# Attention inside a hybrid decoder step: score-buffer placement found by search, the first key head's query blocks in descending order, loads in parts

## What was changed

The first key head runs its query blocks from 15 down to 0; the second from 0 up, with block 8 taken out and put last. A unit's place in the ring is searched among edges of its predecessors, with the oldest possible last unit that it overlaps. Two units are waiting instead of one wherever i is under 8 (before: for the first unit and for 0 < i < 6). Where the ring's overlap does not demand the products at once, a unit's value products are cut in two halves, with the scores of two heads of the next unit between them. Keys and values are loaded in four groups instead of two, in a new order at the start; those of the second key head follow as the descending units free them. The mLSTM loads of a tile and the later weights (`load_first`) are cut in parts and pinned to heads.

```diff
-MIX_UNITS = [(kv, i) for kv in range(KV) for i in range(NB)]
+MIX_UNITS = [(0, i) for i in range(NB - 1, -1, -1)] + [(1, i) for i in range(NB) if i != NB // 2] + [(1, NB // 2)]
...
 def ring_places():
 
-    at, after, cursor = [], [], 0
-    for u, (_, i) in enumerate(MIX_UNITS):
-        size = GQ * (i + 1) * P
-        if cursor + size > RING_COLS:
-            cursor = 0
-        shared = [w for w in range(u) if at[w] < cursor + size and cursor < at[w] + GQ * (MIX_UNITS[w][1] + 1) * P]
-        at.append(cursor)
-        after.append(max(shared, default=-1))
-        cursor += size
+    at, after = [], []
+    for u in range(len(MIX_UNITS)):
+        size = unit_columns(u)
+
+        def last_shared(lo):
+            return max((w for w in range(u) if at[w] < lo + size and lo < at[w] + unit_columns(w)), default=-1)
+        edges = {0, RING_COLS - size}
+        for w in range(max(0, u - 4), u):
+            edges |= {at[w] + unit_columns(w), at[w] - size}
+        place = min((lo for lo in edges if 0 <= lo <= RING_COLS - size), key=lambda lo: (last_shared(lo), lo))
+        after.append(last_shared(place))
+        at.append(place)
     return at, after
...
-    def products(u):
+    def begin_products(u):
         nonlocal turned
         while turned <= min(u + 1, scored):
             events.extend(("X", GQ * turned + h) for h in range(GQ))
             turned += 1
+        events.append(("H", u))
+
+    def end_products(u):
         events.append(("O", u))
     scored = -1
     for u, (kv, i) in enumerate(MIX_UNITS):
-        ahead = 2 if u == 0 or 0 < i < 6 else 1
+        ahead = 2 if i < 8 else 1
+        begun = None
         while waiting and (waiting[0] <= after[u] or len(waiting) > ahead):
-            products(waiting.pop(0))
+            begun = waiting.pop(0)
+            begin_products(begun)
+            if (waiting and (waiting[0] <= after[u] or len(waiting) > ahead)) or begun <= after[u]:
+                end_products(begun)
+                begun = None
         for h in range(GQ):
             n = GQ * u + h
+            if h == 2 and begun is not None:
+                end_products(begun)
             events.append(("S", n, 0))
...
-            load_m(0)
+            load_queries(0)
+            load_keys(0, 0)
+            load_first_memory(0)
             for done, count in mask_stored:
                 sp.wait_ge(done, count)
-            load_a(0)
-            load_keys(0, 0, FIRST_KEYS)
-            load_v(0)
-            load_values(0, 0, FIRST_KEYS)
-            load_a(1)
-            load_m(1)
-            load_keys(0, FIRST_KEYS, NB)
-            load_values(0, FIRST_KEYS, NB)
+            load_mask(0)
+            for g in range(1, KEY_GROUPS):
+                load_keys(0, g)
+            load_first_values(0)
+            load_queries(1)
+            load_mask(1)
+            for g in range(KEY_GROUPS):
+                load_values(0, g)
+            load_first_memory(1)
+            load_decay(sp, 1)
+            load_first_values(1)
...
+                    kv, i = MIX_UNITS[u]
+                    if kv == 0 and i % KEY_GROUP == 0:
+                        after_slot(sp, e)
+                        load_keys(1, i // KEY_GROUP)
...
+                elif e[0] == "F":
+                    load_memory_part(e[1], e[2])
...
-                for b in range(blocks):
+                for b in range(half * (blocks // 2), blocks if half else blocks // 2):
+                    if b % (QUADS * KEY_GROUP) == 0:
+                        pe.wait_ge(v_resident[kv][b // (QUADS * KEY_GROUP)], 16 * QUADS)
```

More of the change, by code:

```diff
@@ L1359 @@
 FIRST_SAMPLE_STEP = 12
-FIRST_KEYS = 4
+KEY_GROUP = 4
+KEY_GROUPS = NB // KEY_GROUP
 def head_width(n):
@@ L1369, in key_pieces, with unit_columns @@
     return len(pieces(head_width(n), 512))
+def unit_columns(u):
+    return GQ * (MIX_UNITS[u][1] + 1) * P
 def ring_places():
-    at, after, cursor = [], [], 0
-    for u, (_, i) in enumerate(MIX_UNITS):
-        size = GQ * (i + 1) * P
-        if cursor + size > RING_COLS:
-            cursor = 0
-        shared = [w for w in range(u) if at[w] < cursor + size and cursor < at[w] + GQ * (MIX_UNITS[w][1] + 1) * P]
-        at.append(cursor)
-        after.append(max(shared, default=-1))
-        cursor += size
+    at, after = [], []
[9 more added lines that the diff above has]
+        at.append(place)
     return at, after
@@ L1411, in memory_steps @@
             at[8 * m - 4 + x] = step
+    for m in range(2, NB):
+        for x in range(7):
+            at[8 * m - 12 + x] = at.get(8 * m - 12 + x, []) + [("F", m, x)]
     at[8 * NB - 4], at[8 * NB - 3] = [("L", 0)], [("L", 1)]
@@ L1453, in mixing_events @@
     for u in waiting:
-        products(u)
+        begin_products(u)
+        end_products(u)
     return events
@@ L1523, in prompt_mixing_phase @@
         po, pb = ps("po", [P, QUADS, 512]), ps("pb", [P, 512])
-        k_resident, v_resident = ([sem(f"{n}_resident{x}") for x in range(2 * KV)] for n in "kv")
+        k_resident, v_resident = ([[sem(f"{n}_resident{kv}{g}") for g in range(KEY_GROUPS)] for kv in range(KV)] for n in "kv")
         state_init = sem("state_init")
@@ L1528, in prompt_mixing_phase @@
         slot_mm, slot_free = sem("slot_mm"), [sem(f"slot_free{x}") for x in range(SLOTS)]
-        turned, values_used = sem("turned"), sem("first_values_used")
+        turned = sem("turned")
         dmat_ready = sem("dmat_ready")
@@ L1597, in _, with load_first_memory, load_first_values, load_memory_part @@
         def _(sp):
-            def load_m(i):
+            def load_first_memory(i):
                 p, rows = i % 2, slice(i * P, (i + 1) * P)
[L1600 to L1610, removed]
+                src = d["qt"][0:8, :, rows].rearrange("(a t) p q -> p a t q", a=2) if i else d["first"][:, 0:T_BQ, :].rearrange("p (a t) q -> p a t q", a=2)
+                sp.dma_start(aqk[p][:, :, :, :], src).then_inc(qk_loaded[p], 16)
+            def load_first_values(i):
                 p, rows = i % 2, slice(i * P, (i + 1) * P)
                 sp.dma_start(av[p][:, :, 0:DV], d["r"][rows, 0:D].rearrange("q (h e) -> q h e", h=AH)).then_inc(v_loaded[p], 16)
-            def load_a(u):
+            def load_memory_part(i, x):
+                p, rows = i % 2, slice(i * P, (i + 1) * P)
+                if x == 0:
+                    after_slot(sp, ("M4", i - 2, AH - 1))
+                if x < 4:
+                    a, t = divmod(2 * x, AH)
+                    sp.dma_start(aqk[p][:, a, t:t + 2, :], d["qt"][2 * x:2 * x + 2, :, rows].rearrange("t p q -> p t q")).then_inc(qk_loaded[p], 16)
+                elif x == 4:
+                    sp.wait_ge(dmat_ready, i - 1)
+                    load_decay(sp, i)
+                else:
+                    t = 2 * (x - 5)
+                    sp.dma_start(av[p][:, t:t + 2, 0:DV], d["r"][rows, DV * t:DV * (t + 2)].rearrange("q (h e) -> q h e", h=2)).then_inc(v_loaded[p], 16)
+            def load_queries(u):
                 p, (kv, i) = u % 2, MIX_UNITS[u]
@@ L1618, in load_a, with load_mask, load_keys, load_values @@
                     after_slot(sp, last_piece(u - 2))
[L1619 to L1627, removed]
+                src = d["qt"][lo:lo + GQ, :, rows].rearrange("t p q -> p t q") if i else d["first"][:, lo:lo + GQ, :]
+                sp.dma_start(bq[p], src).then_inc(a_loaded[p], 16)
+            def load_mask(u):
+                p, i = u % 2, MIX_UNITS[u][1]
+                sp.dma_start(mk[p][:, 0:(i + 1) * P], d["mask"][i, :, 0:(i + 1) * P]).then_inc(a_loaded[p], 16)
+            def load_keys(kv, g):
+                at = slice(g * KEY_GROUP * P, (g + 1) * KEY_GROUP * P)
+                sp.dma_start(kT[:, at], d["qt"][T_BK + kv, :, at]).then_inc(k_resident[kv][g], 16)
+            def load_values(kv, g):
+                lo, hi = g * KEY_GROUP, (g + 1) * KEY_GROUP
                 col = R_BKV + KV * HD + kv * HD
@@ L1630, in load_values @@
                 for a in range(QUADS):
-                    sp.dma_start(v[BLK * a:BLK * a + BLK, QUADS * lo:QUADS * hi, :], src).then_inc(v_resident[2 * kv + (lo > 0)], 16)
-            load_m(0)
+                    sp.dma_start(v[BLK * a:BLK * a + BLK, QUADS * lo:QUADS * hi, :], src).then_inc(v_resident[kv][g], 16)
+            load_queries(0)
+            load_keys(0, 0)
+            load_first_memory(0)
             for done, count in mask_stored:
                 sp.wait_ge(done, count)
-            load_a(0)
-            load_keys(0, 0, FIRST_KEYS)
-            load_v(0)
-            load_values(0, 0, FIRST_KEYS)
-            load_a(1)
-            load_m(1)
-            load_keys(0, FIRST_KEYS, NB)
-            load_values(0, FIRST_KEYS, NB)
+            load_mask(0)
[9 more added lines that the diff above has]
+            load_first_values(1)
             for done in gates_stored:
@@ L1650, in _ @@
             load_inputs(sp)
+            last_sample_head = max(sample_events())
             for e in events:
```

(51 more changed lines are left out.)

## The program it belongs to

```python
def sparse_attend(q, k_sel, v_sel, valid):
    s = jnp.einsum('btngd,btknd->btngk', q, k_sel) * (B_HD ** -0.5)
    s = jnp.where(valid[:, :, None, None, :], s, -jnp.inf)
    p = jax.nn.softmax(s, axis=-1)
    return jnp.einsum('btngk,btknd->btngd', p, v_sel)

def step(carry, blk):                      # mLSTM, chunk by chunk
    C, n, m = carry
    ...
    s = jnp.einsum('bhtd,bhsd->bhts', qb, kb) * dmat
    num = jnp.einsum('bhts,bhsv->bhtv', s, vb) + w_inter[..., None] * jnp.einsum('bhvd,bhtd->bhtv', C, qb)
    ...
    C_new = w_prev[..., None, None] * C + jnp.einsum('bhs,bhsv,bhsd->bhvd', w_s, vb, kb)
```

## Where the time went without the edit

| what | value |
|---|---|
| runs | 4086.96, 4092.59, 4095.04 us |
| profiled execution: own time, span | 4096.27 us, 4094.7 us |
| PE busy in the whole span | 3799.0 us (93%) |
| DVE busy in the whole span | 2997.0 us (73%) |
| PE idle between 2200 and 3100 us, by summing the stretches of 50 and 100 us | 191 us of 900 |
| granted TensorE clock in those stretches | 0.64 to 0.98 of full speed |

### One profiled run, no edit

The page is one execution under the profiler, slowest core; times in us unless marked ns, Lnnn a source line. Parts: engine busy times, 40 slices in busy tenths (PEclk is TensorE's granted clock), DMA queues, the critical chain, the costliest instruction groups (busy, mean ns, idle before and its releaser), DMA issues. The chain is left out here.

```text
span 4094.7 us, 56203 instructions
## 1 busy us (share of the span) xinstructions
PE 3799.0 (93%) x21590; PEld 2365.7 (58%) x21590; DVE 2997.0 (73%) x4154; ACT 1414.6 (35%) x2401; POOL 1669.3 (41%) x1529
## 2 busy tenths in 40 slices
PE   7899999999999999999996897778977899999999
PEld 4555555554466566656664665555645688854444
DVE  5599999699999999999993665545555577753333
ACT  5312111264324444333322665455543222211111
POOL 0000045469777666665552211123202666552111
PEclk9999999999999999999997899889988899999999
DMA  5311232420121212111215432164232755541111
GB/s 218 93 65 52 77 96 83 148 73 36 70 70 46 70 63 69 69 62 62 69 62 125 136 90 65 52 146 125 72 102 87 213 167 167 162 149 56 45 57 45
DMA packets 307376, 379.98 MB, mean 93 GB/s; under 512 B 73531, under 2 KB 233619, under 8 KB 303910
## 3 DMA queue, kind: packets, MB, share of 16 engines
q1 hardware_dynamic: 266714, 260.48, 21.4%
q0 software_dynamic: 19664, 86.31, 5.8%
q10 hardware_dynamic: 20736, 29.66, 2.3%
HBM read 245.79 MB, written 129.28 MB: 92 GB/s over the span
## 5 line engine op out<-in xcount | busy, mean ns | idle before, releaser
L1315 DVE MAX8 best<-score 128x8 f32<-128x384 f32 (+13 forms) x448 | 639.6, 1428 | 23.4 <-POOL score L1283 8.5
L1317 DVE MATCH_REPLACE8 score<-best,score 128x384 f32<-128x384 f32 (+13 forms) x448 | 631.1, 1409 | 0.0
L1761 PE MATMUL mix_slot<-mix_kT,early 128*128 128x512 f32 (+3 forms) x640 | 294.1, 583 | 81.2 <-DMA early<-mask_scr 30.4
L1773 PE MATMUL mix_po<-mix_ring,mix_v 32*128 32x128 f32 x8704 | 276.6, 284 | 87.8 <-issue 74.7
L1773 PEld LDWEIGHTS mix_po<-mix_ring,mix_v 32*128 32x128 f32 x8704 | 268.0, 199 | 103.0 <-issue 102.4
L1072 PE MATMUL pr<-xnT,w_row 128*128 128x347 f32 (+1 forms) x960 | 298.3, 457 | 0.0
L396 PE MATMUL pg<-xnT,wt 128*128 128x416 f32 x800 | 281.8, 515 | 0.0
L1224 POOL TENSOR_TENSOR kT<-kT 128x347 f32<-128x347 f32 (+1 forms) x240 | 194.0, 808 | 214.8 <-ACT kT L1142 208.0
L1072 PEld LDWEIGHTS pr<-xnT,w_row 128*128 128x128 f32 x960 | 180.2, 189 | 106.5 <-issue 10.0
L1997 DVE CUSTOM_DVE_ANT_0 mix_ring<-mix_slot,early 128x512 f32<-128x512 f32 (+3 forms) x128 | 82.0, 640 | 213.6 <-PE mix_slot L1761 212.1
L1591 POOL DMA_DIRECT2D ybt_scr<-early x31 | 24.4, 788 | 522.9 <-ACT early L1899 522.9
(11 more groups left out here) (626 smaller groups left out, 7935.4 us busy)
## 6 DMA issues: line engine op xcount, KB each, us to landing
gt_scr<-kT SPq DMA_DIRECT2D x40, 694.0 KB, 3.3
out_gm<-gt_scr ACTq DMA_DIRECT2D x32, 520.0 KB, 4.7
gt_scr<-kT SPq DMA_DIRECT2D x20, 692.0 KB, 4.1
wt<-in_w_in SPq DMA_DIRECT2D x22, 512.0 KB, 4.1
w0a<-in_w_in SPq DMA_DIRECT2D x11, 1024.0 KB, 6.7
w_row<-in_w_in SPq DMA_DIRECT2D x10, 1024.0 KB, 6.7
qt_scr<-kT POOLq DMA_DIRECT2D x8, 1040.0 KB, 4.2
early<-ybt_scr SPq DMA_DIRECT2D x4, 2080.0 KB, 9.5
```

The source lines that it names most:

```text
L1315: nc.vector.max(best[:, :], sc).then_inc(top_step, 1)
L1317: nc.vector.match_replace(sc, best[:, :], sc, TAKEN).then_inc(top_step, 1)
L1761: mm(s[:, 0:width], bq[p][:, hh, :], kT[:, lo:lo + width], start=True, stop=True).then_inc(slot_mm, 1)
L1773: ins = mm(po[:, a, 0:GQ * BLK], v[rows, b, :], at[rows, :, BLK * b:BLK * b + BLK], start=b == 0, stop=b == blocks - 1)
```

## Forecast, written ahead of the run

The prediction took TensorE to bound the mixing stage, not tightly (idle 191 of 900 us), the opening stretch DMA; 55 + 20 + 10 - 15 = 70 us off 4092.6 gave 4022.6, say 4022 us, range 3980 to 4065.

## Measured

Faster: a run takes 1.7% less time than it did.

| kernel | time, us (median, lowest to highest) | ratio to before, 95% interval |
|---|---|---|
| before | 4092.36 (4086.96 to 4095.04) | 1 |
| after | 4022.74 (4018.57 to 4026.41) | 0.9831 [0.9814, 0.9848] |

The kernel is 69.6 us faster.

A forecast was written before the change was run, and what follows sets the result against it.

The forecast's parts named there:

- waits ahead of products: Mixing stage: of 74.7 us TensorE idles just ahead of value products, in 13 waits, the change takes 55 us away.
- the start: Opening: largest blocks first cover the large loads behind which TensorE waits 21.5 us for a mask, 11.7 for keys; 20 us.
- the clock: With less idle time the granted clock should rise somewhat: 10 us gained.
- the middle: Heads 44 to 84, where small blocks of both key heads meet with sample and mLSTM steps: 15 us charged against the gain.
- five waits that are long by construction: Ahead of value products: fresh units laid over their predecessors (12 over 11, 14 over 13) in each key head, plus the last unit.
- The second half of the step: Ahead of value products: 55 us of the 74.7 us of idle time was taken away and counted in the sum as gain.
- Block 8 last: End of the second key head: block 8 waits behind block 15's products; no size of its own within the 55 us.
- Loads and split products: Splitting products and loads moves no amount of work, so it was given nothing.

## Looking back

### Why the total was right and most of its terms were not

**The main cause.** The gain comes from running the first key head's query blocks from the largest to the smallest. With that order the new kernel took 4028.63 us, its second head's keys and values loaded at once, and with the ascending order and nothing else changed 4093.9 us, which is 1.0014 of the kernel before; the full change has 0.9831. On the old kernel the same reversal, with the loads moved as little as it needs, gave 0.9943, 23 us. The other 46 us need it: under the new order the loads in parts bring 24 to 27 us (0.9943 to 0.9885 without the other parts, 0.9898 to 0.9831 with them), and placement, lag and tail together some 18 to 22 us; under the old order they bring nothing together, with the first loads left in the order made for large units.

Where the order acts: between those two kernels the profiled span differs by 61.4 us, 49.4 us of TensorE's idle time and 12.0 us of its busy time. In its waits in that stage, those for transfers are 33.0 instead of 44.0 us, those for transposes ahead of products 39.2 instead of 51.1, and those for mask and maximum 16.4 instead of 27.0. Little of it lies in the opening, where large units cover the transfers (a wait of 21.0 us for an mLSTM tile becomes 4.9) but the first large unit then waits 12.2 us for its own transposes: from 2190 to 2500 us the idle time is 60.6 against 64.2 us. From 2500 to 2850 us, where the first head ends and the second begins, it is 44.2 against 68.6 us. In ascending order two large units of the first head stand there with their long waits (21.1 us in three waits ahead of products), and the small units of the second head follow them.

**The time.** Forecast 4022 us, measured 4022.74. The four terms were 55 for waits ahead of products, 20 for the start, 10 for the clock and -15 for the middle; the first and the last were badly off, in opposite ways, and the loads in parts were put at nothing. That the sum met the time within 1 us is luck.

**The long waits ahead of products, 55 us.** This step failed. The prediction counted five waits that are long by construction, of which the trace before has four, 45.6 us in all; the fifth, ahead of the last unit's products, is 0.79 us. So 55 us was more than they held. It said that in the new order every large unit overlaps only the unit two before it. That is true of the first key head alone. In the second, the search still lays block 12 over block 11 and block 14 over block 13, and the waits of 12.38 and 13.56 us are there; and the first unit, now the largest, has a fresh one of 12.17 us. Four waits of 45.6 us became three of 38.1, and all idle time ahead of products fell by 16.0 us (87.8 to 71.8), not 55. The second half of the step was wrong too: a wait is not worth its length. With the transposes of those three units moved ahead, the three waits shrank by 24.9 us and the kernel by 7 to 8 (ratio 0.9814 against 0.9831, the intervals overlap), since VectorE's transposes then held up its mask and maximum (17.0 to 31.4 us of waits). Block 8 last, which was to hide the final wait, made no difference that shows by itself (4024.69 us without it): a wait of 13.56 us stands one unit earlier instead, ahead of block 14's products.

**The start, 20 us.** Right for the waits that it named, not for the opening as a whole. Mask and keys held TensorE for 21.5 + 11.7 us before, one mask for 12.8 after: 20.4 us. But the first large unit's wait of 12.17 us came in, and from 2190 to 2500 us all idle time fell by only 4.2 us (70.1 to 65.9). Not foreseen was the mask of 8.9 us at the second head's start, which went as well, while values (8.0 us) and an mLSTM tile (5.3 instead of 2.7 us) came in.

**The middle, -15 us.** Wrong in sign, and the place of most of the gain: idle time from 2500 to 2850 us fell by 40.2 us (77.7 to 37.5), of the 57.0 us in all. Where the small blocks of both heads meet, TensorE was busy 95.41 and 83.95 us of the two stretches of 100 from 2500 and 2600 us, against 79.48 and 72.02 at the same times before, and the sample turns waited less for ScalarE (16.1 against 19.5 us). The prediction took 72.02 as the mark of small heads; but that stretch of the kernel before held an 11.78 us wait for block 14's transposes, which is a large unit. The row was read for the wrong stage.

**Loads and split products, nothing.** The prediction gave them nothing because they move no amount of work. Right for the halves: with whole products and the old lag the kernel took 4024.85 us. Wrong for the loads: with those of before, 0.9898 against 0.9831, 27 us. The amount of work does not settle it, since SyncE issues masks, queries, keys, values and tiles one after another: in the kernel before, seven transfers of the second head's values kept it issuing for 25.70 us from 2689.29 us on (those of 768 KB took 13.8 us from issue to landing), an mLSTM tile followed, and the queries and the mask behind them were issued at 2728.39 and 2734.26 us; TensorE waited 8.9 us for them, until 2740.54. With only the order reversed, such a wait was 13.5 us. The Trainium skill states an order further down the same way, in "DMA: Bandwidth & Descriptors", section "Queues, rings and completion order": on each DMA engine the descriptors of an issuing engine's ring are consumed in ring order. These traces show only the order of issue; no run here shows that of the rings. Of the 27 us, the second head's loads in groups explain at most some 6 to 8 (4028.63 us with them at once) and the mLSTM tiles' parts some 11 (4034.86 us with a tile's loads in one go), each at or within the noise; the rest was not taken apart.

**The clock, 10 us.** Near. The same 21590 matmuls were busy 14.2 us less, and the mean granted clock went from 0.962 to 0.971. The two levels are seen in single score matmuls, 592 ns at the median and 1222 ns at most in the kernel before, about a factor of two: 2.4 and 1.2 GHz. "TensorE: Matmul & The Clock Gate" of the Trainium skill, Part 1, gives these two as the busy and the idle clock. The trace agrees: of the stretches of the kernel before from 2200 to 3100 us, the one with the lowest granted clock, 0.64, is that from 2200 to 2250 us, in which TensorE was busy for only 20.98 of 50 us.

**What stays open.** The search for places in the score buffer was not undone by itself, so it may carry the whole of the 18 to 22 us of placement, lag, halves and block 8; shown is only that the lag with the halves, and block 8, are each worth no more than a few us while the search stays. Nor are those 22 us firm: with all of these parts undone the same kernel took from 4030.21 to 4056.83 us, its fastest run at a mean granted clock of 0.971 and the others at 0.964 or 0.965. What sets the clock from run to run, no run shows. Nor was the ascending order tried with first loads in an order made for small units, so of the 65 us between the two orders in the new kernel the part that such an order would win back is not known.

### What to carry to other kernels

When a stage begins with a burst of transfers and its units differ in size, try a large unit first, and cut and order what one engine issues by when it is needed; the two helped each other here, and the cuts, in the order made for large units, gave nothing while the units at the start were small. Then look where in time the idle time fell: most of the gain here lay where the two heads meet, and little in the opening. Before a wait is counted as gain, list from the schedule which units it will still strike in the new order, and ask which engine's work it stands for: here 24.9 us less waiting was worth 7 to 8. When undoing one part of a change at a time shows little, undo them together as well, and each of them: here the part left standing, the search, may be the one that matters.

### What was not expected of the hardware

Removing waits gave back busy time too, somewhat more than the 10 us forecast for the clock: with 57.0 us less idle, the same 21590 matmuls were busy 14.2 us less, a fifth of the 71.2 us by which the span fell. The two do not go in step: with an mLSTM tile's loads in one go TensorE was busy 14.5 us longer than in the new kernel, with only 4.0 us more idle time. And one kernel can differ so from run to run: the one with only the new order and the loads in parts took 4030.21 us at a mean granted clock of 0.971 and 4056.83 us at 0.964.
